# Biases of two linear blocks written by ScalarE into their PSUM bank, in an expert loop on one core

## The chip, the cores and the metric

The kernel runs on one core of one Trainium2 chip. The metric is the device time of one execution in microseconds (us), the median of several runs. One profiled execution gives the trace from which all rows below are taken. The engines are PE (TensorE; PEld its weight loads), DVE (VectorE), ACT (ScalarE), POOL (GpSimd) and SP (which here only issues DMAs); 16 DMA engines serve all queues.

## The reference

One decoder layer on 512 tokens of width 1024: a state-space mixer and a retention mixer are merged by gates, and a mixture of experts follows. The part that the change touches is the expert network:

```python
logits = ht @ router_w + router_b
top_vals, top_idx = lax.top_k(logits, TOP_K)          # 4 of 32 experts for each token
gates = softmax(top_vals)
# for each block of 128 rows that go to expert e:
gu = xb @ w1[e] + b1[e]                               # 1024 -> 2048, gate and linear columns interleaved
x_glu = minimum(gu[..., ::2], 7.0)
x_lin = clip(gu[..., 1::2], -7.0, 7.0)
y = (x_glu * sigmoid(1.702 * x_glu) * (x_lin + 1.0)) @ w2[e] + b2[e]
```

Each row of y is scaled by its gate and added to its token.

## The kernel before

**Stages.** A trunk (projections, mixers, output projection) takes the first part of the run; routing follows; then a loop over items. An item is one expert with up to 128 rows. Here the 32 experts give 32 items, 31 in the loop and a last one written apart (`last_item`). Each engine has its own copy of the loop, and semaphores tie the copies together.

**One item on PE.** The weights of an expert come in 12 chunks of 1 MB (`EC` = 12): 8 of the first matrix, 4 of the second. They pass in the order of `BODY`: two chunks for the first linear block (L0), two for the second gate block (G1), two for the second linear block (L1), two for the first half of the down projection (D0), two for the next item's first gate block (G0), and two for the second half of the down projection (D1). Products are done in float32r with the operands split in a rounded high part and a remainder: ACT rounds a chunk (`round_chunk`, L967), DVE subtracts (`split_chunk`, L1338), and PE does 12 products of 128x128 by 128x512 for a chunk (L1803, L1804, L1807). ACT rounds three chunks ahead of PE, DVE splits two chunks ahead.

**Banks.** The gate blocks accumulate in PSUM bank 0, the linear blocks in bank 1, the down projection in banks 6 and 7, and the transposes of the rows in banks 4 and 5. Each of the four blocks of an item begins with a bias product (`bias`, L1795), which opens the accumulation: `pick`, a 128x128 selection of the item's expert, times the bias rows of all experts, held in two parts in `b1_hl`. DVE reads bank 1 with the clamp of `combine` (L1422), ACT reads bank 0 (`gated`, L1001).

**Loads.** SP issues the chunk loads in order into a ring of 12 slots: `load(e, i, c)` waits until PE has used chunk c of item i - 1, which frees the slot, and issues the load of chunk c of item i (L520). ACT rounds that chunk when PE has used the chunk four places ahead of it, so eight chunks after the issue.

**Rows.** POOL gathers the rows of the next item from memory by an indirect DMA (L724) into `xe`, and scatters results with addition (L740). Its order for an item is: gather for item i + 1, copy of the index (L736, which waits for that gather), scatter of item i when ACT has written both halves of the results (`results`, L1008), fetch of the next gate (L730), and for the next item a copy (L721) and the next gather. PE transposes the gathered rows ahead of D0 (`rows`, L1785).

**Between the stages.** SP writes the layer's rows and running sums out, loads the first item's chunks by name (`first_load`), and waits for the first gather. ACT does the exponentials of the gates, rounds the first chunks (`round_first`), and sends the gates out.

Of the kernel before, what the change touches and what calls it, by code (L numbers as in the profile page):

```python
# [19 lines left out]
ACT = mybir.ActivationFunctionType  # L20
AX = mybir.AxisListType

P = 128
D = 1024
SEQ = 512
NT = SEQ // P
# [31 lines left out]
NC5 = 512  # L58
KQ = 4
# [116 lines left out]
def build(nc, x, pos, wt, we, par, s5bc, s5cc, b1, b2, rw, g_ffn, g_fin, cst, dmask, out):  # L176
# [4 lines left out]
    with ExitStack() as ctx:  # L181
# [10 lines left out]
        def rounded(name, where, start, *shape):  # L192

            return nc.alloc_sbuf_tensor_at(name, [P, *shape], F32R, offset=place[where] + 4 * start)

        def sem(name):
            return ctx.enter_context(nc.semaphore(name))
# [81 lines left out]
        b1_hl = rounded("b1_hl", "big1", 0, 2 * DFF)[:, :]  # L279
        x_hi, x_lo = (rounded(f"x_{n}", "big2", i * D, KD, P) for i, n in enumerate(("hi", "lo")))  # L280
        b1_raw = ring[:, 11, :]
        w_hi = [rounded(f"w_hi{i}", f"big{3 + i // 2}", (i % 2) * CH, CH)[:, :] for i in range(N_HI)]
        u_t, l_t, a_t = (big[0][:, CH + i * NC5:CH + (i + 1) * NC5] for i in range(3))
        a_hi, a_lo = (rounded(f"a_{n}", "big2", (2 + i) * D, FT, P) for i, n in enumerate(("hi", "lo")))
# [97 lines left out]
        get_ready, put_ready = sem("get_ready"), sem("put_ready")  # L382
        index_seen = sem("index_seen")
        b1_zero, b1_in, b1_ready = sem("b1_zero"), sem("b1_in"), sem("b1_ready")
        b1_one, b1_rounded = sem("b1_one"), sem("b1_rounded")
        pick_ready = sem("pick_ready")
        w_rounded, w_split, w_used = sem("w_rounded"), sem("w_split"), sem("w_used")
        x_full, x_rounded, x_split = sem("x_full"), sem("x_rounded"), sem("x_split")
        u_ready, l_ready, act_ready = sem("u_ready"), sem("l_ready"), sem("act_ready")
# [57 lines left out]
        def bc(ap, n):  # L447

            return ap.unsqueeze(2).to_broadcast([ap.shape[0], ap.shape[1], n])

        block = ctx.enter_context(nc.Block())


        @block.sync
        def _(sp):
# [29 lines left out]
            def rows_out(i):  # L485
                sp.wait_ge(h2_ready, i + 1)
                sp.dma_start(h2_dram[i * P:(i + 1) * P, 0:D], h2[:, i % 2, :]).then_inc(h2_out[i], 16)
# [19 lines left out]
                first_load(c, last)  # L507
            sums_out(NT - 1)
            rows_out(NT - 1)
            first_load(4, "wo7")  # L510
            sp.wait_ge(moved, 16)
            sp.wait_ge(gates_out, 32)
# [10 lines left out]
            def expert(i):  # L523
                return sp.value_load(item_e[0:1, bass.ds(i, 1)], min_val=0, max_val=E - 1)

            def item(i):
                now, after = expert(i), expert(i + 1)
                for c in range(HI_AHEAD, EC):
                    load(after if BODY[c][0] else now, i, c)
                for c in range(HI_AHEAD):  # L530
                    load(after, i + 1, c)

            def last_item(i):

                now = expert(i)
                before = sp.value_load(item_e[0:1, N_ITEMS:N_ITEMS + 1], min_val=E - 2, max_val=N_ITEMS - 2)
                for c in LAST[HI_AHEAD:]:
                    slot = ring_slot(FIRST + c)
                    sp.wait_ge(*done(before, c))
                    sp.dma_start(ring[:, slot, :], we[bass.ds(now, 1), BODY[c][1]].rearrange("o p n -> (o p) n"))                        .then_inc(landed[slot], 16)  # L540
                    if c == G0 - 1:
                        for v in range(3):
                            sp.dma_start(b2_s[v * E:(v + 1) * E, :], b2).then_inc(moe_in, 16)
                        sp.dma_start(gvec, g_fin.partition_broadcast(P)).then_inc(gfin_in, 16)
                sp.wait_ge(moved, i * 32 + 16)
                for t in range(NT):
                    sp.dma_start(tot[t], sum_dram[t * P:(t + 1) * P, :]).then_inc(sum_in[t], 16)
# [3 lines left out]
            for c in (G0, G0 + 1):  # L551
                slot = ring_slot(FIRST + c)
                sp.dma_start(ring[:, slot, :], we[bass.ds(second, 1), BODY[c][1]].rearrange("o p n -> (o p) n"))\
                    .then_inc(landed[slot], 16)
            for c in (D1, D1 + 1):
                slot = ring_slot(FIRST + c)
                sp.wait_ge(w_used, FIRST + c - RING + 1)
                sp.dma_start(ring[:, slot, :], we[0, BODY[c][1]]).then_inc(landed[slot], 16)
# [214 lines left out]
        def _(act):  # L773
# [163 lines left out]
                    round_chunk_t(C_OUT + 2)  # L937
            round_chunk_t(C_OUT + 3)
            act.wait_ge(b1_in, 32)
            linear = b1_raw[0:2 * E, :].rearrange("p (a t n) -> p a t n", a=2, t=2)[:, :, 1, :]  # L940
            act.activation(linear, linear, ACT.Identity, bias=ones[0:2 * E, 0:1]).then_inc(b1_one, 1)
            act.wait_ge(b1_one, 1)
            act.wait_ge(b1_zero, 1)
            act.activation(b1_hl, b1_raw, ACT.Copy).then_inc(b1_rounded, 1)
            def turned_rows(j):
# [30 lines left out]
            for i in range(NT):  # L976
                act.activation(lg[:, i, :], lg[:, i, :], ACT.Exp, bias=negm[:, i:i + 1]).then_inc(gate_exp, 1)
            round_first(2)
            def round_rows(i, h):
                act.wait_ge(x_full, i * 2 + (h + 1))  # L980
                act.activation(x_hi[:, 4 * h:4 * h + 4, :].rearrange("p k t -> p (k t)"), bank[4 + h][:, :],
                               ACT.Copy).then_inc(x_rounded, 1)
# [28 lines left out]
            def item(i):  # L1011
                for c in range(EC):
                    act.wait_ge(w_used, i * EC + (FIRST + c))
                    if c + HI_AHEAD < EC:
                        round_chunk(i, c + HI_AHEAD)
                    else:
                        round_chunk(i + 1, c + HI_AHEAD - EC)
                    if c == 4:
                        round_acts(i, 0)
                        act.wait_ge(act_ready, i * 2 + 1)  # L1020
                        gated(i, 1, G1 + 1)
                    if c == 6:
                        round_rows(i + 1, 0)
                        round_rows(i + 1, 1)
                    if c == 8:
                        round_acts(i, 1)
                    if c == 10:
                        act.wait_ge(act_ready, i * 2 + 2)
                        gated(i + 1, 0, -1)
                    if c == 11:  # L1030
                        results(i, 0)
                results(i, 1)

            def last_item(i):
                for p, c in enumerate(LAST):
                    act.wait_ge(w_used, i * EC + (FIRST + p))
                    if p + HI_AHEAD < len(LAST):
                        round_chunk(i, LAST[p + HI_AHEAD], p + HI_AHEAD)
                    if c == 4:
                        round_acts(i, 0)  # L1040
                        act.wait_ge(act_ready, i * 2 + 1)
                        gated(i, 1, G1 + 1)
                    if c == 6:
                        act.wait_ge(moe_in, 48)
                        act.activation(b2_hl, b2_s, ACT.Copy).then_inc(b2_rounded, 1)
                    if c == 7:
                        round_acts(i, 1)
                results(i, 0, True)
                results(i, 1, True)
# [464 lines left out]
        def _(pe):  # L1514
# [279 lines left out]
            def bias(b, block):  # L1794
                MM(bank[b][:, :], pick, b1_hl[:, block * NC5:(block + 1) * NC5], start=True, stop=False)  # L1795

            def products(dst, hi, lo, k0, s, i, first, final, r=None):

                w_l = w_lo[ring_slot(s if r is None else r)].rearrange("p (k n) -> p k n", k=KQ)
                w_h = w_hi[hi_slot(s)].rearrange("p (k n) -> p k n", k=KQ)  # L1800
                pe.wait_ge(w_rounded, i * EC + (s + 1))
                for k in range(KQ):
                    MM(dst, hi[:, k0 + k, :], w_h[:, k, :], start=(first and k == 0), stop=False)  # L1803
                    MM(dst, lo[:, k0 + k, :], w_h[:, k, :], start=False, stop=False)  # L1804
                pe.wait_ge(w_split, i * EC + (s + 1))
                for k in range(KQ):
                    last = MM(dst, hi[:, k0 + k, :], w_l[:, k, :], start=False, stop=(final and k == KQ - 1))  # L1807
                last.then_inc(w_used, 1)

            def gate_up(b, half, s, i):  # L1810
                products(bank[b][:, :], x_hi, x_lo, KQ * half, s, i, False, half == 1)

            def down(d, half, s, i, r=None):
                products(bank[6 + d][:, :], a_hi, a_lo, KQ * half, s, i, half == 0, half == 1, r)
# [11 lines left out]
            def last_item(i):  # L1826
                for p, c in enumerate(LAST):
                    s, half = FIRST + p, c % 2
                    if c == L0:
                        bias(1, 1)  # L1830
                    if c == G1:
                        pe.wait_ge(u_ready, i * 2 + 1)
                        bias(0, 2)
                    if c == L1:
                        transpose_acts(i, 0)
                        bias(1, 3)
                    if c == D0:
                        pe.wait_ge(a_split, i * 2 + 1)
                    if c == D1:
# [23 lines left out]
            def item(i):  # L1863

                for c in range(EC):
                    s, half = FIRST + c, c % 2
                    if c == L0:
                        bias(1, 1)
                    if c == G1:
                        pe.wait_ge(u_ready, i * 2 + 1)  # L1870
                        bias(0, 2)
                    if c == L1:
                        transpose_acts(i, 0)
                        bias(1, 3)
                    if c == D0:
                        rows(i * 32 + 32)
                        pe.wait_ge(a_split, i * 2 + 1)
# [16 lines left out]
                    else:  # L1894
                        down(half, 1, s, i)

            pe.wait_ge(first_ready, 1)
            rows(16)
            b = start("tb0")
# [117 lines left out]
```

## Time and profile before

| | us |
|---|---|
| median of 3 runs | 1648.22 (1648.14 to 1648.82) |
| the profiled execution | 1647.2 |
| its span, from the first to the last instruction | 1645.4 |
| PE busy | 1605.0 (98% of the span) |
| DVE busy | 1286.0 (78%) |
| ACT busy | 1029.7 (63%) |
| POOL busy | 487.7 (30%) |

Busy time is the time in which an engine has an instruction in work. Matmuls overlap in the pipeline, so the rate of PE is read from the distance of their starts. The DMA share is the mean busy share of the 16 DMA engines; the landing of a DMA is the time from its issue to the semaphore that tells of it.

### The profile page before, as it was taken

The numbers are of one execution on the slowest core, as the hardware profiler recorded it, in microseconds if no ns is written. First come the engines' busy times: TensorE is split into PE (matmuls) and PEld (weight loads), VectorE is DVE, ScalarE is ACT, GpSimd is POOL, SyncE is SP. The second block draws the span as 40 slices with busy tenths as digits, with TensorE's granted clock in tenths as the row PEclk, the third lists the DMA queues.
The fourth block names the chain that finished last, engine by engine and source line by source line (L and its number), as shares of the span: only waits on it lengthen the run. The fifth ranks groups of instructions, "written<-read, shape, count | busy, mean of one in ns | idle before, by whom it ended". The sixth has DMA issues, their size and how long they took to land.

```text
span 1645.4 us, 23201 instructions
## 1 busy us (share of the span) xinstructions
PE 1605.0 (98%) x7833; PEld 1336.0 (81%) x7833; DVE 1286.0 (78%) x1035; ACT 1029.7 (63%) x835; POOL 487.7 (30%) x393
## 2 busy tenths in 40 slices
PE   6999999999979999999999999999999999999997
PEld 5899888878857888888888888888888888888885
DVE  5644541265578899999899999899999899999986
ACT  4232232253337777777777777777777777777774
POOL 3969993000011322222222222232222232222220
PEclk9999999999989999999999999999999999999999
DMA  5231122235359999999999999999999999999992
GB/s 224 79 107 52 52 103 77 77 128 205 115 202 411 367 368 373 374 368 362 376 367 370 366 372 371 369 371 372 368 368 367 369 374 372 365 375 362 385 324 103
DMA packets 76612, 473.46 MB, mean 288 GB/s; under 512 B 14187, under 2 KB 14323, under 8 KB 23008
## 3 DMA queue, kind: packets, MB, share of 16 engines
q1 hardware_dynamic: 64544, 450.27, 71.5%
q0 software_dynamic: 9104, 16.87, 4.2%
q10 hardware_dynamic: 2928, 5.83, 1.0%
q8 instruction: 25, 0.41, 0.1%
q14 instruction: 11, 0.09, 0.0%
HBM read 465.72 MB, written 22.74 MB: 297 GB/s over the span
## 4 chain that ended last, share of the span: by engine, by line
PE 91%; DVE 4%; DMA 3%; issue 1%; POOL 1%; ACT 1%; POOLq 0%; DVEq 0%; ACTq 0%
PE bank L1803 20%; PE bank L1804 20%; PE bank L1807 20%; PE bank L1542 16%; PE bank L1562 3%; PE bank L1753 2%; DMA big<-h_rows,get 2%; PE bank L1785 2%; PE bank L1795 2%; PE bank L1791 2%; PE bank L1644 1%; DVE w_lo L1092 1%; PE bank L1633 1%; DMA ring<-wt 1%; PE bank L1742 0%
## 5 line engine op out<-in xcount | busy, mean ns | idle before, releaser
L1338 DVE TENSOR_TENSOR w_lo<-ring,w_hi 128x2048 fp32r<-128x2048 f32 x380 | 864.2, 2288 | 67.2 <-ACT w_hi L967 61.5
L967 ACT ACTIVATE w_hi<-ring 128x2048 fp32r<-128x2048 f32 x379 | 727.5, 1920 | 261.6 <-PE bank L1807 261.5
L1803 PE MATMUL bank<-w_hi,x_hi 128*128 128x512 f32 x1024 | 399.8, 390 | 0.3 <-DVE x_lo L1351 0.3
L1804 PE MATMUL bank<-w_hi,x_lo 128*128 128x512 f32 x1024 | 399.7, 390 | 0.0
L1807 PE MATMUL bank<-w_lo,x_hi 128*128 128x512 f32 x1024 | 274.2, 390 | 0.0
L1804 PEld LDWEIGHTS bank<-w_hi,x_lo 128*128 128x128 f32 x1024 | 192.3, 188 | 40.9
L1807 PEld LDWEIGHTS bank<-w_lo,x_hi 128*128 128x128 f32 x1024 | 192.3, 188 | 40.2
L1803 PEld LDWEIGHTS bank<-w_hi,x_hi 128*128 128x128 f32 x1024 | 192.5, 188 | 39.1 <-DVE x_lo L1351 0.8
L740 POOL DMA_INDIRECT sums<-big,put x31 | 49.7, 1604 | 564.2 <-ACT big L1008 564.2
L1803 PE MATMUL bank<-w_hi,a_hi 128*128 128x512 f32 x512 | 202.5, 395 | 0.0
L1804 PE MATMUL bank<-w_hi,a_lo 128*128 128x512 f32 x512 | 199.7, 390 | 0.0
L1807 PE MATMUL bank<-w_lo,a_hi 128*128 128x512 f32 x512 | 137.2, 390 | 0.0
L1092 DVE TENSOR_TENSOR w_lo<-ring,t_hi 128x2048 fp32r<-128x2048 f32 x31 | 80.0, 2579 | 64.7 <-ACT t_hi L802 64.7
L1542 PE MATMUL bank<-h_hi,t_hi 128*128 128x512 f32 x288 | 120.0, 417 | 5.8 <-DVE h_lo L1113 5.0
L736 POOL COPY put<-get_i 128x1 int32 x31 | 54.8, 1768 | 237.4 <-DMA big<-h_rows,get 237.4
L1542 PE MATMUL bank<-h_hi,w_lo 128*128 128x512 f32 x288 | 113.5, 394 | 0.0
L1542 PE MATMUL bank<-h_lo,t_hi 128*128 128x512 f32 x288 | 113.1, 393 | 0.0
L1807 PEld LDWEIGHTS bank<-w_lo,a_hi 128*128 128x128 f32 x512 | 96.1, 188 | 20.2
L802 ACT ACTIVATE t_hi<-ring 128x2048 fp32r<-128x2048 f32 x31 | 59.2, 1911 | 84.2 <-PE bank L1542 79.3
L1804 PEld LDWEIGHTS bank<-w_hi,a_lo 128*128 128x128 f32 x512 | 96.3, 188 | 19.1
L1803 PEld LDWEIGHTS bank<-w_hi,a_hi 128*128 128x128 f32 x512 | 96.2, 188 | 19.1
L730 POOL COPY gate<-big 128x1 f32 x31 | 71.1, 2294 | 0.0
(317 smaller groups left out, 2053.6 us busy)
## 6 DMA issues: line engine op xcount, KB each, us to landing
ring<-we SPq DMA_DIRECT2D x384, 1024.0 KB, 7.0
ring<-wt SPq DMA_DIRECT2D x33, 1024.0 KB, 4.9
big<-x ACTq DMA_DIRECT2D x8, 512.0 KB, 7.3
sums<-big SPq DMA_DIRECT2D x4, 512.0 KB, 2.8
h_rows<-big SPq DMA_DIRECT2D x4, 512.0 KB, 2.8
big<-dmask SPq DMA_DIRECT2D x1, 1024.0 KB, 13.1
big<-sums SPq DMA_DIRECT2D x2, 512.0 KB, 3.9
ring<-sums SPq DMA_DIRECT2D x2, 512.0 KB, 5.9
```

The costliest lines, as they stand in the source:

```text
L730: pool.tensor_copy(gate_1[:, :], xe[:, bass.ds(e + D, 1)]).then_inc(gate_here, 1)
L736: pool.tensor_copy(put_1[:, :], get_i[:, bass.ds(i, 1)]).then_inc(put_ready, 1)
L740: pool.indirect_dma_start(sum_dram, bass.IndirectOffsetOnAxis(put_1[:, 0:1], 0), ye, None, bounds_check=token_bound, oob_is_err=False, com ...
L802: act.activation(t_high(n), ring[:, t_slot(n), :], ACT.Copy).then_inc(t_rounded, 1)
L967: act.activation(w_hi[hi_slot(s)], ring[:, ring_slot(FIRST + c), :], ACT.Copy).then_inc(w_rounded, 1)
L1092: TT(w_lo[t_slot(n)], ring[:, t_slot(n), :], t_high(n).bitcast(F32), ALU.subtract)\
L1338: TT(w_lo[slot], ring[:, slot, :], w_hi[hi_slot(s)].bitcast(F32), ALU.subtract).then_inc(w_split, 1)
L1542: last = MM(b[:, :], w[:, k, cols], r[:, k, :], start=(k == 0 and n == 0), stop=(k == k_tiles - 1 and n == 2))
L1562: last = MM(b[:, a * CW:(a + 1) * CW], h[:, k, i * P:(i + 1) * P], w[:, k, :], start=(k == 0 and n == 0), stop=(k == KD - 1 and n == 2))
L1803: MM(dst, hi[:, k0 + k, :], w_h[:, k, :], start=(first and k == 0), stop=False)
L1804: MM(dst, lo[:, k0 + k, :], w_h[:, k, :], start=False, stop=False)
L1807: last = MM(dst, hi[:, k0 + k, :], w_l[:, k, :], start=False, stop=(final and k == KQ - 1))
```

## The change

The two bias products of the linear blocks are gone. In their place the bias row of the item's expert, one row of 512 numbers, is loaded by SP into all 128 partitions (`b1_lin`, two halves in the space of `uT`, one for each linear block), and ACT writes that row plus one into bank 1 (`seed`), onto which PE accumulates without opening the bank. One product whose result is overwritten (`opened`) opens bank 1 once before the loop. The addition of one to the linear columns of the bias rows, which ACT did once ahead of the loop, goes into the seed. The gate blocks keep their bias products.

SP issues the load for the second block of an item after its chunk 4, and the load for the next item's first block after chunk 9. ACT writes the seed for the second block ahead of its rounding at step 3 of an item, and the seed for the next item's first block behind its rounding at step 9.

```diff
+        b1_lin = uT.rearrange("p c t -> p (c t)")[:, 0:2 * NC5]
...
+        def seeds(i, p):
+            return seeded, i * 2 + (p + 1)
...
 (SP, between the stages)
             rows_out(NT - 1)
+            sp.wait_ge(squares, 2 * NT)
+            for p in range(2):
+                sp.dma_start(b1_lin[:, p * NC5:(p + 1) * NC5], b1[0, (2 * p + 1) * NC5:(2 * p + 2) * NC5].partition_broadcast(P))\
+                    .then_inc(lin_in[p], 16)
             first_load(4, "wo7")
...
 (SP, loop)
+            def linear_bias(e, p):
+                sp.dma_start(b1_lin[:, p * NC5:(p + 1) * NC5],
+                             b1[bass.ds(e, 1), (2 * p + 1) * NC5:(2 * p + 2) * NC5]
+                             .rearrange("o n -> (o n)").partition_broadcast(P)).then_inc(lin_in[p], 16)
             def item(i):
                 now, after = expert(i), expert(i + 1)
                 for c in range(HI_AHEAD, EC):
                     load(after if BODY[c][0] else now, i, c)
+                    if c == 4:
+                        sp.wait_ge(seeded, i * 2)
+                        linear_bias(now, 1)
+                    if c == 9:
+                        sp.wait_ge(*seeds(i, 0))
+                        linear_bias(after, 0)
...
 (ACT, ahead of the loop)
-            linear = b1_raw[0:2 * E, :].rearrange("p (a t n) -> p a t n", a=2, t=2)[:, :, 1, :]
-            act.activation(linear, linear, ACT.Identity, bias=ones[0:2 * E, 0:1]).then_inc(b1_one, 1)
-            act.wait_ge(b1_one, 1)
...
             round_first(2)
+            def seed(i, p, first=False):
+                if not first:
+                    act.wait_ge(l_ready, i * 2 + p)
+                act.wait_ge(lin_in[p], i * 16 + 16)
+                act.activation(bank[1][:, :], b1_lin[:, p * NC5:(p + 1) * NC5], ACT.Identity,
+                               bias=ones[:, 0:1]).then_inc(seeded, 1)
+            act.wait_ge(opened, 1)
+            seed(0, 0, True)
...
 (ACT, loop)
                     act.wait_ge(w_used, i * EC + (FIRST + c))
+                    if c == 3:
+                        seed(i, 1)
...
+                    if c == 9:
+                        seed(i + 1, 0)
...
 (PE)
                     if c == L0:
-                        bias(1, 1)
+                        pe.wait_ge(*seeds(i, 0))
...
                         transpose_acts(i, 0)
-                        bias(1, 3)
+                        pe.wait_ge(*seeds(i, 1))
...
+            pe.wait_ge(*emptied("xt6"))
+            MM(bank[1][:, :], ident, cst_s[:, 0:NC5], start=True, stop=True).then_inc(opened, 1)
             pe.wait_ge(first_ready, 1)
```

`last_item` is changed in the same way on SP, ACT and PE, and its rounding of `b2_s` waits for the last seed, since it shares the space of `b1_lin`.

## Rows read from the trace of the kernel before

**Rows 1.** The head of the page, and the chain that ended last by engine.

```profile
span 1645.4 us, 23201 instructions
...
PE 91%; DVE 4%; DMA 3%; issue 1%; POOL 1%; ACT 1%; POOLq 0%; DVEq 0%; ACTq 0%
```

**Rows 2.** Window of one item: length, busy by engine, clock, DMA share, GB/s.

```profile
1067.05:1102.47 35.42, 35.42 (x166) 29.40 (x165) 32.26 (x22) 27.09 (x21) 8.83 (x5) 1.00 0.99 377
```

**Rows 3.** Waits from 540 to 1600 us: total us, times, longest.

```profile
PEld bank L1785 <- DMA big<-h_rows,get: 3.5, 11, 0.6
```

**Rows 4.** Order of time, ACT and POOL, one item: start, us, instruction, idle before.

```profile
1065.54 0.69 ACT L1008 ACTIVATE big<-bank,gate 128x512 f32<-128x512 f32 x1 [0.15 <-PE bank L1807]
...
1067.05 1.60 POOL L740 DMA_INDIRECT sums<-big,put  x1 [17.91 <-ACT big L1008]
...
1073.66 1.48 POOL L724 DMA_INDIRECT big<-h_rows,get  x1 [0.81 <-POOL get L721]
```

**Rows 5.** The gathers (L724) from 540 to 1600 us.

```profile
DMA to landing us min/median/max: 8.7/8.9/9.5
```

**Rows 6.** Order of time, PE, the same item: its first products, its transposes.

```profile
1065.34 0.39 PE L1795 MATMUL bank<-b_hl,pick 128*128 128x512 f32 x1
1065.57 0.39 PE L1803 MATMUL bank<-w_hi,x_hi 128*128 128x512 f32 x1
...
1082.81 1.04 PE L1785 MATMUL bank<-cst_s,big 128*128 128x128 f32 x8
```

**Rows 7.** Groups by line, 700 to 1600 us: busy, mean ns, idle before.

```profile
L1795 PE MATMUL bank<-b_hl,pick 128*128 128x512 f32 x101 | 43.7, 433 | 0.0
...
L1008 ACT ACTIVATE big<-bank,gate 128x512 f32<-128x512 f32 x52 | 35.3, 679 | 3.9 <-PE bank L1807 2.9
```

**Rows 8.** Order of time, DVE and ACT, the same item, around the seeds' places.

```profile
1072.73 0.69 DVE L1422 TENSOR_SCALAR big<-bank 128x512 f32<-128x512 f32 x1
...
1074.15 1.92 ACT L967 ACTIVATE w_hi<-ring 128x2048 fp32r<-128x2048 f32 x1 [0.95 <-PE bank L1807]
...
1092.88 1.92 ACT L967 ACTIVATE w_hi<-ring 128x2048 fp32r<-128x2048 f32 x1 [1.10 <-PE bank L1807]
1095.52 1.92 ACT L967 ACTIVATE w_hi<-ring 128x2048 fp32r<-128x2048 f32 x1 [0.72 <-PE bank L1807]
...
1098.32 1.92 ACT L967 ACTIVATE w_hi<-ring 128x2048 fp32r<-128x2048 f32 x1 [0.40 <-PE bank L1807]
```

**Rows 9.** DMA queue of the positions' load, 9.88:10.4 and 10.4:11.0: packets, MB, share.

```profile
q10 hardware_dynamic: 93, 0.19, 107.6%
...
q10 hardware_dynamic: 32, 0.07, 77.7%
```

**Rows 10.** DMA in 1591.8:1594.3 (g_fin), and in 498:525 (full queues).

```profile
q1 hardware_dynamic: 159, 0.54, 71.4%
...
DMA packets 1657, 11.27 MB, mean 417 GB/s; under 512 B 250, under 2 KB 250, under 8 KB 317
```

**Rows 11.** Loads of chunks (L520), from 1550, 501 (first item), 784.4, 855.5 us.

```profile
DMA to landing us min/median/max: 4.7/4.8/5.2
...
DMA to landing us min/median/max: 6.4/8.1/10.9
...
DMA to landing us min/median/max: 5.8/7.6/9.4
...
DMA to landing us min/median/max: 6.6/7.0/7.7
```

**Rows 12.** Order of time, SP and PE, between the stages.

```profile
474.21 13.97 SPq L460 DMA_DIRECT2D ring<-we  x4
...
485.19 1.94 PE L1785 MATMUL bank<-cst_s,big 128*128 128x128 f32 x8 [7.26 <-DMA big<-h_rows,get]
```

More of the change, by code:

```diff
@@ L384, in build @@
         b1_zero, b1_in, b1_ready = sem("b1_zero"), sem("b1_in"), sem("b1_ready")
-        b1_one, b1_rounded = sem("b1_one"), sem("b1_rounded")
+        b1_rounded = sem("b1_rounded")
         pick_ready = sem("pick_ready")
+        lin_in = [sem(f"lin_in{p}") for p in range(2)]
+        opened, seeded = sem("opened"), sem("seeded")
         w_rounded, w_split, w_used = sem("w_rounded"), sem("w_split"), sem("w_used")
@@ L540, in last_item @@
                     sp.dma_start(ring[:, slot, :], we[bass.ds(now, 1), BODY[c][1]].rearrange("o p n -> (o p) n"))                        .then_inc(landed[slot], 16)
+                    if c == 4:
+                        sp.wait_ge(seeded, i * 2)
+                        linear_bias(now, 1)
                     if c == G0 - 1:
@@ L554, in _ @@
                     .then_inc(landed[slot], 16)
+            sp.wait_ge(*seeds(0, 0))
+            linear_bias(second, 0)
             for c in (D1, D1 + 1):
@@ L1036, in last_item @@
                     act.wait_ge(w_used, i * EC + (FIRST + p))
+                    if c == 3:
+                        seed(i, 1)
                     if p + HI_AHEAD < len(LAST):
@@ L1044, in last_item @@
                         act.wait_ge(moe_in, 48)
+                        act.wait_ge(*seeds(i, 1))
                         act.activation(b2_hl, b2_s, ACT.Copy).then_inc(b2_rounded, 1)
@@ L1795, in bias, with products, MM @@
                 MM(bank[b][:, :], pick, b1_hl[:, block * NC5:(block + 1) * NC5], start=True, stop=False)
-            def products(dst, hi, lo, k0, s, i, first, final, r=None):
+            def products(dst, hi, lo, k0, s, i, first, final, r=None, onto_seed=False):
+                def MM(*a, **k):
+                    return pe.matmul(*a, skip_group_check=onto_seed, **k)
                 w_l = w_lo[ring_slot(s if r is None else r)].rearrange("p (k n) -> p k n", k=KQ)
@@ L1810, in gate_up @@
             def gate_up(b, half, s, i):
-                products(bank[b][:, :], x_hi, x_lo, KQ * half, s, i, False, half == 1)
+                products(bank[b][:, :], x_hi, x_lo, KQ * half, s, i, False, half == 1, onto_seed=(b == 1))
             def down(d, half, s, i, r=None):
@@ L1867, in item @@
                     if c == L0:
-                        bias(1, 1)
+                        pe.wait_ge(*seeds(i, 0))
                     if c == G1:
@@ L1873, in item @@
                         transpose_acts(i, 0)
-                        bias(1, 3)
+                        pe.wait_ge(*seeds(i, 1))
                     if c == D0:
```

## The prediction

> **What bounds the kernel now.** I read the head of the page first: a span of 1645.4 us, with TensorE (PE) on 91% of the chain that ended last [rows 1]. The profiled execution took 1647.2 us, 1.8 us more than its span and 1.0 us less than the median of the runs (1648.22), so a change worked out against the execution is carried to the median unchanged. 0.2% of the median, 3.3 us, is about what a measurement of this kernel can tell from no change.
>
> Then the windows. One expert item, cut from the start of one scatter to the start of the next, lasts 35.42 us, and PE is busy for all of it; but the 16 DMA engines are busy too, with a share of 0.99 at 377 GB/s [rows 2]. About 31 such items make up two thirds of the run. So two resources are near their end at once, and the share alone doesn't say which has room. PE has none. For the DMA engines I went on to the landings of the weight loads (below).
>
> Last, the waits and the order of time, to see what holds PE up: only one wait shows, the transposes of the next item's rows (L1785) behind the gather, 3.5 us in 11 of the items [rows 3]. This small figure hides a close race. Follow one item [rows 4]: ScalarE finishes the last result (L1008) at 1065.54 + 0.69 = 1066.23; GpSimd then scatters (L740), fetches the gate, copies the index and issues the gather (L724) at 1073.66, 7.43 us later. A gather lands 8.7 to 9.5 us after its issue, 8.9 in the median [rows 5], so the rows are there 16.3 us after the result, and with some 0.1 us to start on them at 16.4. PE comes to its transposes at 1082.81, 16.58 us after the same result [rows 6]. PE is only about 0.17 us behind the data, and where the gather takes over 9.1 us PE already waits.
>
> **The change part by part.**
>
> *Removed from PE.* Two of the four bias products of each item, 64 of the 128 in all. In PE's order of time one starts at 1065.34 and the next product at 1065.57 [rows 6]: 0.23 us each, the rate at which 512-column products follow one another (the 0.43 us that the groups by line give for one is its length in a pipeline [rows 7]). 64 x 0.23 = 14.7 us, if nothing took their place. Both lie between the start of an item and its transposes of rows, and that is the stretch in which the gather runs. The gather's chain starts at the end of the item before and contains no bias product. So PE comes 0.46 us earlier to a gather that lands when it did, waits some 0.3 us there, and keeps the 0.17 us. 31 x 0.17 = 5.3 us is what is left of 14.7; what is late next is the gather.
>
> *Added to ScalarE.* 64 writes of 128x512 into the bank, with a bias operand. The nearest row is L1008, the same size with an operand of one value per partition, 0.68 us [rows 7] (taken either way; a few hundredths change nothing). They are put ahead of or behind a rounding of weights (L967). For the second linear block the seed stands before the rounding at 1074.15; the clamp that frees the bank (L1422) is over by 1073.42 [rows 8], so there is no wait for it. For the next item's first block it stands behind the rounding at 1092.88, which ends at 1094.80; 0.68 more is 1095.48, just ahead of the next rounding at 1095.52, which waits for PE anyway [rows 8]. Queued behind are the roundings, then VectorE's splits, which have two chunks in hand, and the results. The cover is thin (0.04 us, then another 0.4 us of idle time in front of the rounding at 1098.32), but it holds: nothing. If it were gone, a late L1008 would move the gather by as much, at worst 0.3 us an item, 9 us.
>
> *Added to SP and the DMA queues.* This is where I see the cost. Two loads an item, each one row of 2 KB of HBM written to all 128 partitions: 256 packets and 0.5 MB beside the 12 weight loads of 1 MB, on the same queue. SP's own waits for `seeded` are met by the time that it comes to them, since each comes after a wait for a later chunk of PE. The price of such a load: the trace has one of the same shape, the positions. In its first half (9.88 to 10.4 us) 93 packets took 107.6% of 16 engines for 0.52 us, 96 ns each; later (10.4 to 11.0) 32 packets took 77.7% for 0.6 us, 233 ns each [rows 9]. It begins fast and slows while all engines read one row. The load of g_fin, one row of 4 KB to all partitions behind weight loads, shows it too: 0.54 MB took 71.4% of the engines for 2.5 us, 302 GB/s of their time, where full queues of weight loads reach 417 [rows 10]. So the slowing doesn't belong to the start of the kernel. I take the middle of the two, 165 ns: 256 x 165 / 16 = 2.64 us of all engines per item; bounds 1.54 (96 ns) and 3.73 (233 ns).
>
> How much room have the engines? Landing of a weight load: 4.7 us when nothing is ahead (from 1550), 7.0 in the usual item. After a slow scatter it peaked at 9.4 us (from 784) and two items later at 7.7 [rows 11]: at least 0.85 us recovered per item, more if the level of 7 was reached before. I take 1.4 us of room per item; bounds 0.35 (the share of 0.99) and 3.4 (a whole item at 417 GB/s would need 35.42 x 377 / 417 = 32 us).
>
> So an item asks 35.42 - 1.4 + 2.64 = 36.66 us of the DMA engines, where PE and the gather would do it in 35.25: 1.41 us too much. It isn't felt at once: the ring holds twelve chunks, and a load issued when its slot is freed is rounded eight chunks later, 8 x 2.95 = 23.6 us, against a landing of 7.0. The loads may fall back by 16.6 us. (The first item begins with a peak of 10.9 us [rows 11], which takes up to 4 us of that; the three chunks that ScalarE is ahead of PE give about as much back.) That lasts 16.6 / 1.41 = 12 items, 0.17 us each faster: -2.0 us. The other 19 run at the DMA engines' pace: 19 x 1.24 = +23.6 us. What is late next is ScalarE's rounding, then PE.
>
> *Start.* The removed ScalarE addition to the bias rows lay off the path. The two first loads go out ahead of the weight load at 474.21; they push it by some 2.6 us into the first gather, whose landing PE awaits at 485.19 [rows 12]. A gather's spread is 0.8 us [rows 5]; I take half, +0.4 us (0 to 0.8). The opening product falls into PE's wait of 7.26 us there: nothing.
>
> Sum: -2.0 + 23.6 + 0.4 = +22.0 us; 1647.2 becomes 1669.2, and the median 1648.2 becomes 1670.
>
> On the DMA limit there is a rule of the Trainium skill, in DMA: Bandwidth & Descriptors, section Where 436 GB/s comes from: from HBM to SBUF the memory's limit of about 358 GB/s per core binds, not the ports' 435. The rows disagree, as 417 GB/s was held for 27 us [rows 10], and the sum goes by them. By the rule there would be no room at all; that is the third rival.
>
> **The rivals.** *The loads are hidden.* If a bias packet costs 96 ns, or the room is 2.4 us, the excess is at most 1.54 - 1.4 + 0.17 = 0.31 us an item, 9.6 us in all, inside the 16.6 us of the ring. Then only the gather decides: -5.3 + 0.4, 1643, or up to 1648 where the added traffic makes gathers land 0.1 to 0.2 us later. For it: the fast half of the positions' load, and engines that read ahead. Against it: the slow half. It turns at an excess of 16.6 / 31 = 0.54 us, a packet of 111 ns.
>
> *The whole 14.7 us arrive*, 1634: this needs gathers that land 0.3 us sooner as well, and nothing in the change moves them.
>
> *No room at all.* With the share of 0.99 taken as it stands (0.35 us of room), the excess is 2.46 us, the ring is used up in 7 items, and 24 items at +2.29 give 1702. By the page's 358 GB/s the loop would have been at its limit already. Against it: the recovery from 9.4 to 7.7 us.
>
> *ScalarE is late* with the results: +9 us, 1657, without waits for weights.
>
> **How the numbers follow.** The forecast (the bias loads overload the DMA engines, ScalarE ends up waiting for weights) 0.55; hidden 0.31, of which 0.09 below 1644.9 and 0.22 within 3.3 us of the present time; the whole gain 0.04; no room 0.07; ScalarE late 0.03. Faster 0.09 + 0.04 = 0.13, same 0.22, slower 0.65. The likeliest case by itself spans 1655 to 1695 (packets of about 130 to 220 ns, with 1.4 us of room). For the whole, 1643 to 1695 leaves out the full gain, the case without room and the ends of the rest.
>
> **What would show it.** Per item 2 fewer products on PE, and a growing wait of L1785's weight loads for the gather, some 0.3 us in nearly every item of the first third: that shows the first step. Landings of weight loads that climb item by item from 7 us to well over 20, and then idle time of ScalarE's L967 that ends with the landing of `ring`, with items of 36 to 37 us: that shows the second. Landings that stay under 20 us would prove it wrong, and bring 1643 to 1648. A bias load's packets can be priced directly from the DMA share. ScalarE's L1008 more than 0.1 us later after PE's last product would show the thin cover gone.

## The result and the profile after

The changed kernel takes 1635.14 us (median of 4 runs, 1634.31 to 1636.96) against 1648.45 us (4 runs, 1648.14 to 1648.82): ratio 0.9918, 95% interval 0.9907 to 0.993. It is 13.3 us faster, where 1670 us was forecast and the range began at 1643. The profiled execution took 1634.31 us with a span of 1632.3.

The head of the changed kernel's page and its chain [rows 1]; then its busiest DMA queue (packets, MB, share of 16 engines):

```profile
span 1632.3 us, 23391 instructions
...
q1 hardware_dynamic: 73760, 467.05, 72.9%
...
PE 88%; DVE 4%; DMA 4%; issue 1%; POOL 1%; ACT 1%; POOLq 0%; DVEq 0%; ACTq 0%
```

One item from scatter to scatter, and the whole loop, in the changed kernel (columns as in [rows 2]):

```profile
1061.07:1096.07 35.00, 35.00 (x164) 28.91 (x163) 32.17 (x22) 28.25 (x23) 8.30 (x5) 1.00 1.02 394
540.00:1560.00 1020.00, 1019.42 (x4715) 843.20 (x4715) 937.64 (x613) 822.62 (x641) 243.33 (x147) 1.00 1.00 389
```

The loop in the kernel before:

```profile
540.00:1580.00 1040.00, 1039.67 (x4812) 861.28 (x4811) 946.75 (x617) 794.16 (x587) 251.92 (x148) 1.00 0.98 370
```

An item is 35.00 us instead of 35.42, with two instructions of PE fewer and ScalarE 1.2 us busier; the queues move 389 GB/s instead of 370 and keep up. The loop's own arithmetic: the transposes of the first item start at 485.2 us in both kernels, those of the last item 12.8 us sooner (1566.66 against 1579.44), and what follows is 0.4 us shorter. Over 30 items the mean from one item's transposes to the next fell from 35.47 to 35.06 us. So the gain is the whole of the two products (0.45 us an item) but for some 0.04 us.

Order of time of one item in the changed kernel [rows 4, 6], DVE's split shown too: start, us, instruction, idle before:

```profile
1059.35 0.39 PE L1843 MATMUL bank<-w_hi,x_hi 128*128 128x512 f32 x1
1059.55 0.69 ACT L1044 ACTIVATE big<-bank,gate 128x512 f32<-128x512 f32 x1 [0.23 <-PE bank L1843]
...
1061.07 1.60 POOL L768 DMA_INDIRECT sums<-big,put  x1 [18.09 <-ACT big L1044]
...
1062.08 4.52 DVE L1381 TENSOR_TENSOR w_lo<-ring,w_hi 128x2048 fp32r<-128x2048 f32 x2 [1.00 <-ACT w_hi L992]
...
1064.90 1.74 POOL L749 COPY get<-get_i 128x1 int32 x1 [0.49 <-POOL gate L758]
...
1067.45 1.48 POOL L752 DMA_INDIRECT big<-h_rows,get  x1 [0.81 <-POOL get L749]
...
1076.38 1.09 PE L1828 MATMUL bank<-cst_s,big 128*128 128x128 f32 x8
```

The same two engines in the kernel before, a little ahead of its gather, with the rounding that the split waits for; then the loop's first index copy, made at a moment when no split runs:

```profile
1068.56 1.92 ACT L967 ACTIVATE w_hi<-ring 128x2048 fp32r<-128x2048 f32 x1 [0.53 <-PE bank L1807]
...
1070.52 2.29 DVE L1338 TENSOR_TENSOR w_lo<-ring,w_hi 128x2048 fp32r<-128x2048 f32 x1 [0.16 <-ACT w_hi L967]
...
1070.89 1.96 POOL L721 COPY get<-get_i 128x1 int32 x1 [0.49 <-POOL gate L730]
...
496.57 0.18 POOL L721 COPY get<-get_i 128x1 int32 x1 [1.14 <-issue]
```

Here is what the prediction didn't see. The result ends at 1059.55 + 0.69 = 1060.24 and the gather is issued 7.21 us later; before, it was 7.43 us [rows 4]. The difference lies in GpSimd's copy of the index, 1.74 us instead of 1.96. That copy of one number per partition starts when it can and ends with VectorE's split: before, the split ends at 1072.81 and the copy at 1072.85; after, 1066.60 and 1066.64. In the traces of the two kernels each of the 60 such copies between 535 and 1580 us ends 0.04 us behind a split, where the same copy without a split beside it took 0.18 us. The Trainium skill has the rule in SBUF — State Buffer, section Who interferes with whom: a VectorE instruction with two inputs in SBUF contends with a GpSimd instruction that reads SBUF, through a read port that the two share. The split has two such inputs, and the 60 ends agree. The split waits for ScalarE's rounding, the rounding for PE's chunk, and that chunk stood behind the first bias product. So the gather's chain did contain one of the two products that were removed.

What PE waits for from 540 to 1580 us in the changed kernel [rows 3]:

```profile
PEld bank L1828 <- DMA big<-h_rows,get: 6.6, 19, 0.7
```

The landings of its gathers, then of its weight loads early and late in the loop [rows 5, 11]:

```profile
DMA to landing us min/median/max: 8.6/8.8/9.3
...
DMA to landing us min/median/max: 7.0/9.3/11.2
...
DMA to landing us min/median/max: 8.8/11.8/13.9
```

PE now waits for the gather in 19 items instead of 11, yet only 6.6 us in all (of its weight loads; what that costs an item is measured below). Weight loads land in 9.3 us (540 to 760 us) and 11.8 us (1400 to 1560), against 6.8 and 7.1 before: the queues are fuller, and the longest landing between 540 and 1600 us, 13.9 us, is far from the 23.6 us at which the prediction has the ring used up.

Groups of the changed kernel from 700 to 1600 us (busy, mean ns, idle before): the roundings, the seeds, the results, the bias products left [rows 7].

```profile
L992 ACT ACTIVATE w_hi<-ring 128x2048 fp32r<-128x2048 f32 x309 | 592.6, 1918 | 139.4 <-PE bank L1843 134.3
...
L1009 ACT ACTIVATE bank<-uT,cst_s 128x512 f32<-128x512 f32 x52 | 35.5, 683 | 28.2 <-PE bank L1843 28.2
L1044 ACT ACTIVATE big<-bank,gate 128x512 f32<-128x512 f32 x52 | 35.3, 679 | 5.9 <-PE bank L1843 5.9
L1838 PE MATMUL bank<-b_hl,pick 128*128 128x512 f32 x51 | 22.0, 432 | 0.0
```

and the roundings in the kernel before:

```profile
L967 ACT ACTIVATE w_hi<-ring 128x2048 fp32r<-128x2048 f32 x305 | 585.5, 1920 | 209.1 <-PE bank L1807 209.0
```

ScalarE's idle time ahead of roundings fell by 69.7 us; 35.5 of that became seeds and 28.2 became the wait ahead of them. The seeds cost nothing, as predicted, at 0.68 us each.

### The profile page after: what moved, and what is told of

Its sections match the earlier page's. It is cut to its first block, busy times and chain, and to the rows that moved or that the text cites. A ratio compares the mean times of both kernels' runs of the same rounds, so it can differ in the third digit from the quotient of the medians.

```text
span 1632.3 us, 23391 instructions
## 1 busy us (share of the span) xinstructions
PE 1593.4 (98%) x7771; PEld 1323.5 (81%) x7771; DVE 1284.6 (79%) x1035; ACT 1066.7 (65%) x898; POOL 478.2 (29%) x393
## 4 chain that ended last, share of the span: by engine, by line
PE 88%; DVE 4%; DMA 4%; issue 1%; POOL 1%; ACT 1%; POOLq 0%; DVEq 0%; ACTq 0%
PE bank L1843 59%; PE bank L1585 16%; PE bank L1605 3%; DMA big<-h_rows,get 3%; PE bank L1796 2%; PE bank L1828 2%; PE bank L1834 2%; PE bank L1687 1%; PE bank L1838 1%; POOL gate L758 1%; DVE w_lo L1135 1%; PE bank L1676 1%; POOL get L749 1%; DMA ring<-wt 1%; PE bank L1785 0%
```

## The experiments

All edits are against the changed kernel unless said otherwise. Two theories stood at first: that the gather's chain had been shortened by the first product (theory A), and that its own removal from PE's order was enough (the prediction's rival in which all 14.7 us arrive). They grew together into one, of **two bounds**: an item takes the longer of PE's own order, and the gather's chain.

**Loads and seeds kept, all products back** (kept_products; a seed is then overwritten by its product, and the products' biases have their ones again):

```
 if c == L0:  pe.wait_ge(*seeds(i, 0))
+             bias(1, 1)
 if c == L1:  pe.wait_ge(*seeds(i, 1))
+             bias(1, 3)
```

> The bias loads and ScalarE's seeds as in the changed kernel, but all four bias products stay on PE (they open the bank and overwrite the seed). The prediction's step (the loads overload the DMA engines): about 22 to 24 us slower than the kernel before, 1670, with landings of weight loads climbing past 20 us. Hidden loads (a bias packet of 106 ns as the changed kernel's trace has it): 1648 to 1650, landings of 9 to 12 us.

1648.59 us, ratio 1.0002 (0.9993 to 1.0011). At the old pace of an item, everything that the change adds costs nothing that can be measured, the loads above all. That refutes the overload directly.

**One block seeded alone** (first_only and second_only: the other block keeps its product, its load and seed are gone).

```
# first_only
-    pe.wait_ge(*seeds(i, 1))
+    bias(1, 3)
# second_only
-    pe.wait_ge(*seeds(i, 0))
+    bias(1, 1)
```

> Only the first linear block is seeded; the second keeps its product. Theory A (the first product stands in the chain that leads to the gather: it delays chunk 0's release, ScalarE's rounding of chunk 4, VectorE's split, and GpSimd's index copy that ends with the split): gather issued 7.2 us after the result instead of 7.43, gain 31 x 0.23 = 7 us, 1641. Theory B (the chain is untouched, only PE's slack of 0.17 us an item is gained): 7.43 us, 1643 or more.

> Only the second linear block is seeded; the first keeps its product. Theory A: the chain is not shortened (gather issued 7.43 us after the result), PE comes 0.23 us earlier and keeps 0.1 to 0.17 of it: gain 3 to 5 us, 1643 to 1645. If each product counts by itself (no race with the gather): 7 us, 1641.

First block alone 1642.99 us, 0.9967 (0.9955 to 0.9979); second alone 1647.64, 0.9991 (0.9982 to 1.0). So 5.8 and 1.2 us, which don't add up to 13.3. The waits of PE's weight loads from 540 to 1560 us say why; first of first_only, then of second_only:

```profile
PEld bank L1821 <- DMA big<-h_rows,get: 6.3, 16, 0.7
```

```profile
PEld bank L1822 <- DMA big<-h_rows,get: 12.9, 29, 1.5
```

With the second product alone gone, the first still delays the gather's issue (7.43 us after the result), and PE waits for the gather in 29 items of 30. With the first alone gone the issue comes at 7.20 us. Both gains are smaller than expected (7 us for the first, 3 to 5 for the second); the gathers landed after 9.07 us in the mean in both, against 8.99 in the kernel before. The 1.2 us are at the edge of what these runs can tell from nothing.

**The first product moved behind its first chunk**, in the kernel before (moved_product): PE does as much as before, but the split and the index copy no longer stand behind the product.

```
-    if c == L0:
-        bias(1, 1)
+    if c == L0 + 1:
+        MM(bank[1][:, :], pick, b1_hl[:, NC5:2 * NC5], start=False, stop=False)
```

> The kernel before with one edit: the bias product of the first linear block stands behind that block's first chunk instead of ahead of it. Nothing is removed, no load, no seed. Theory A: the chain gets 0.23 us shorter (gather issued 7.2 us after the result), PE's waits for the gather (3.7 us in all) go away: 1644 to 1645. Theory B: nothing moves, 1648.

1648.52 us, 1.0003 (0.9994 to 1.0012), where theory A forecast 1644 to 1645. Theory A alone is not enough. Its mechanism is there: the index copy in the moved product's trace (minimum, median, maximum ns),

```profile
L721 POOL COPY get<-get_i x30: 1714/1736/1743, 539.8 to 1567.9; 128x1 int32 x30
```

the same copy in the kernel before,

```profile
L721 POOL COPY get<-get_i x30: 1942/1964/1970, 538.9 to 1567.2; 128x1 int32 x30
```

and what PE's weight loads wait for in the moved product's trace from 540 to 1560 us:

```profile
PEld bank L1785 <- DMA big<-h_rows,get: 0.9, 1, 0.9
```

The gather is issued 0.23 us sooner, and PE has all but stopped waiting for it. But the time stays, because PE's own order is still 35.43 us long. In the kernel before PE was the bound, not the gather.

**No bias loads in the loop** (no_loads; every item is seeded with the first expert's bias rows, so the biases of the others are left out):

```
-    if c == 4:
-        sp.wait_ge(seeded, i * 2)
-        linear_bias(now, 1)
-    if c == 9:
-        sp.wait_ge(*seeds(i, 0))
-        linear_bias(after, 0)
```

> The changed kernel without the bias loads inside the loop: every item is seeded with the first expert's rows, which are loaded once. If the loads are hidden: 1634 to 1636 as the changed kernel, landings of weight loads back at 7 us; up to 2 us faster if they delay gathers. If they cost DMA time that PE feels: clearly faster, 1630 or less.

1641.66 us, 0.996 (0.9946 to 0.9973): 6.5 us slower than with the loads, which no theory had expected. The gather's landing in this kernel, and the waits of PE's weight loads:

```profile
DMA to landing us min/median/max: 8.8/9.1/9.5
```

```profile
PEld bank L1817 <- DMA big<-h_rows,get: 14.2, 29, 0.8
```

Gathers land in 9.1 us instead of 8.8, and PE waits in 29 items. Why they land later without the loads stays open (see the end).

**Rows of 4 KB instead of 2** (rows_4k: each load brings the gate block's bias as well, unused):

```
-    b1[bass.ds(e, 1), (2 * p + 1) * NC5:(2 * p + 2) * NC5]
+    b1[bass.ds(e, 1), 2 * p * NC5:(2 * p + 2) * NC5]
```

> The changed kernel with bias rows of 4 KB instead of 2 KB (the gate's columns are loaded too and not used): the same 256 packets an item, twice the bytes. If the DMA engines' room is nearly used up (landings at the end of the changed kernel's loop climb from 10 to 14 us): 1.5 to 1.8 us an item too much, the ring used up after some 9 items, 1660 to 1675, ScalarE waits for weights. If there is room left: 1635.

1658.02 us, 1.0055 (1.0041 to 1.0069), 2 us under the range expected: items stay at 35.0 us for about 15 items, not 9. Then the overload is there; ScalarE's waits from 540 to 1580 us, and the landings of all weight loads (median):

```profile
ACT w_hi L993 <- DMA ring<-we: 82.0, 79, 2.3
```

```profile
ring<-we SPq DMA_DIRECT2D x384, 1024.0 KB, 21.2
```

**The index copied early.** GpSimd copies the next gather's index as soon as the gather before has landed, so that the gather is issued 5.38 us after the result instead of 7.43 or 7.20; in the kernel before (early_before) and in the changed one (early_after):

```
-    pool.tensor_copy(get_1[:, :], get_i[:, bass.ds(i, 1)]).then_inc(get_ready, 1)
     pool.wait_ge(get_ready, i)
...
     pool.tensor_copy(put_1[:, :], get_i[:, bass.ds(i, 1)]).then_inc(put_ready, 1)
+    pool.tensor_copy(get_1[:, :], get_i[:, bass.ds(i + 2, 1)]).then_inc(get_ready, 1)
```

> The kernel before with one edit on GpSimd: the copy of the next gather's index is made right after the gather before it has landed, while GpSimd waits for results, and no longer between the scatter and the gather. The gather is issued some 2.5 us sooner. If the gather holds PE: PE's waits of 3.7 us go, 1644 to 1645. If it doesn't: 1648.

> The changed kernel with the same edit on GpSimd. If the gather still holds PE there (7.3 us of waits): 1627 to 1629. With the gather out of the way in both, the two removed products should give their whole 14.7 us against the run above. If the gather doesn't hold it: 1635.

1646.85 us, 0.999 (0.9981 to 0.9999), and 1634.06 us, 0.9909 (0.9895 to 0.9922). In neither trace does PE wait for the gather in any item from 540 to 1560 us; the rows land 1.4 and 1.1 us ahead of their transposes. So these two show PE's own order bare: 35.430 and 34.977 us an item, the same to 0.01 us in the mean and the median. Two products are worth 0.453 us, 0.227 each. Both times missed what was expected of them (1644 to 1645, and 1627 to 1629): those forecasts counted the weight loads' waits for the gather in full, but without these waits an item got only 0.04 and 0.08 us shorter, 1.2 and 2.5 us in 30 items. The two loops differ by 30 x 0.453 = 13.6 us, the two times by 12.8; single executions differ by some us ahead of the loop (over all traces the second item's transposes start at 514.1 to 519.2 us).

That gives a table. The chain is 18.84 us from the transposes to the end of the result, plus the issue, the gather's mean landing, and 0.05 us (the least time seen from landing to the transposes). All in us; "mean" is the mean from one item's transposes to the next over 30 items.

| kernel | PE's order | chain: 18.89 + issue + landing | mean | time |
|---|---|---|---|---|
| before | 35.43 | 7.43 + 8.99 = 35.31 | 35.47 | 1648.45 |
| kept products | 35.43 | 7.43 + 8.94 = 35.26 | 35.50 | 1648.59 |
| moved product | 35.43 | 7.20 + 9.05 = 35.14 | 35.46 | 1648.52 |
| first only | 35.20 | 7.20 + 9.07 = 35.16 | 35.30 | 1642.99 |
| second only | 35.20 | 7.43 + 9.07 = 35.39 | 35.44 | 1647.64 |
| no loads | 34.98 | 7.20 + 9.12 = 35.21 | 35.27 | 1641.66 |
| changed | 34.98 | 7.20 + 8.88 = 34.97 | 35.06 | 1635.14 |

The mean follows the longer of the two, and lies 0.03 to 0.1 us above it, most where they are close, as single gathers in one trace spread by 0.7 to 1.3 us. Where the gather binds in nearly every item (second only, no loads), the mean is this sum by its making, as its terms are measured; what tests the bounds is PE's order from other kernels, and the runs that follow. To test the table on cases it wasn't made from, the early copy was put into the two kernels that the gather had bound (early_second, early_no_loads); a rival was that the second product is worth little anyway, and that the loads help PE in some other way.

> Second linear block alone seeded, as in the run before, and GpSimd's index copy for the next gather made right behind the gather before, so that the gather is issued some 2 us sooner. Two bounds (an item takes the longer of TensorE's own order, 35.43 us less 0.227 us for each product that is gone, and the chain through the gather, 18.84 + 7.43 + 8.97 + 0.05 us): with the gather out of the way the item is 35.20 us, 7.0 us less in the loop than the kernel before with the early copy (1646.85), so about 1640 us, with the gather landing over 1 us ahead of the rows' transposes. Rival (this product is worth little wherever it stands, 1.2 us as measured): about 1645.6 us.

> The kernel without the bias rows' loads in the loop (it adds the first expert's bias rows throughout, so that its output is another), with the early index copy. Two bounds: the 6.5 us that it lost against the changed kernel went through the gather alone (9.12 us of landing against 8.84), so with the gather ahead the item is 34.98 us and the time that of the changed kernel with the early copy, about 1634 us (1632 to 1636). Rival (the loads help TensorE in some other way): still 6 to 7 us above it, about 1641 us.

1639.46 us, 0.9947 (0.9934 to 0.9961), with items of 35.203 us; and 1633.39 us, 0.991 (0.9895 to 0.9925), with items of 34.977 us. Both as the two bounds have it, both rivals fall. What the kernel without loads had lost, it had lost at the gather.

**A third block** (third_block, on top of early_after): the second gate block's bank is seeded too, from a third load of 256 KB, straight behind the silu that empties it.

```
+    def gate_seed(i):
+        act.wait_ge(u_ready, i * 2 + 1)
+        act.wait_ge(lin_in[2], i * 16 + 16)
+        act.activation(bank[0][:, :], b1_lin[:, 2 * NC5:3 * NC5], ACT.Copy).then_inc(seeded, 1)
...
     gated(i + 1, 0, -1)
+    gate_seed(i + 1)
...
-    pe.wait_ge(u_ready, i * 2 + 1)
-    bias(0, 2)
+    pe.wait_ge(*seeds(i, 2))
```

> The changed kernel with the early index copy, and the second gate block's bias seeded as well, straight behind the silu that empties its bank; its row is a third load of 256 KB per item. Two bounds: TensorE's order gets shorter by a third product, 34.75 us per item, about 1627 us, if the queues have room. Room by the packets' common durations (309 ns for 8 KB, 84 ns for 2 KB): 33.13 + 0.67 = 33.8 us of 34.75 per engine and item, 97%, just room, so 1627 to 1630. Rival (no room, as with rows of 4 KB, where the same sum gave 34.3 of 35.0 us, 98%): the ring's last weights come late and the time is 1640 or more. Rival (ScalarE's third seed is late for the second gate block): TensorE waits for ScalarE ahead of it and the time stays at 1634.

1644.48 us, 0.9974 (0.9963 to 0.9984): 10 us slower than with two blocks, the rival without room. Its trace shows both halves of the forecast of the changed kernel, one load later. Landings of weight loads from 540 to 700, 960 to 1100 and 1200 to 1350 us, and ScalarE's waits:

```profile
DMA to landing us min/median/max: 8.5/12.0/15.4
...
DMA to landing us min/median/max: 19.5/22.3/24.4
...
DMA to landing us min/median/max: 22.1/25.2/27.2
```

```profile
ACT w_hi L998 <- DMA ring<-we: 79.9, 94, 2.8
```

For 18 items the landings climb and nothing is felt: 34.75 us an item, a third product less. Then the ring is used up, and the items take 35.5 us (35.1 to 35.8, but for one of 37.4), the queues' own pace. Not all of the loss is the queues': here, and with rows of 4 KB, the last item's last two weight loads are issued later than in the changed kernel, behind a wait of SP for a seed (ahead of the loads of `b2_s`, which shares the space of the longer `b1_lin`), and ScalarE waits 2.7 us for these two. What follows the last transposes is 10.1 and 7.7 us longer in the two.

**The third block in the first 12 items alone** (third_part): the loops are cut in two at item 12, with the third load and seed in the first part.

```
-    with pe.Fori(0, E - 1) as i:
+    with pe.Fori(0, THIRD) as i:
+        item(i, True)
+    with pe.Fori(THIRD, E - 1) as i:
         item(i)
```

> The third seed and its load in the first 12 items alone; from item 12 on the changed kernel with the early index copy. Two bounds, with the ring as a store: with three loads the queues fall behind by some 0.75 us per item (35.5 us where they set the pace, against TensorE's 34.75), and in the run before that debt stayed without cost for 18 items, some 13 us; twelve items owe 9 us, the 19 that follow at two loads add little, so that the weights never come late, and the time is that of the changed kernel with the early copy less 12 x 0.227 = 2.7 us, about 1631 us. Rival (the queues can't hold a debt behind two loads per item either): late weights in the last items, 1636 or more. Rival (the change of loops costs TensorE its gain): 1634.

1631.59 us (1631.04 to 1632.2), 0.9895 (0.9879 to 0.9912), the fastest of all, and 2.5 us under early_after where 2.7 were expected. Landings of its weight loads from 850 to 960 us, when the third load ends, and from 1400 to 1560:

```profile
DMA to landing us min/median/max: 14.7/17.3/18.8
...
DMA to landing us min/median/max: 11.0/13.9/15.4
```

The debt of 12 items is carried, and with two loads an item the queues even pay some of it back.

## Why the prediction was wrong

**Removed from PE.** Two steps failed. The first is "The gather's chain starts at the end of the item before and contains no bias product". The first of the two products was in it, through ScalarE's rounding, VectorE's split and GpSimd's index copy, which ended with the split in each of the 60 cases. Its removal brought the gather's issue 0.23 us forward, and a mean landing of 8.88 instead of 8.99 us, whose cause is not settled, did the rest: PE keeps 0.41 of its 0.45 us an item, not 0.17. The 0.23 us a product were right (0.227), and so was the 0.17 us by which the data were ahead of PE in the median. In the mean PE's order was the longer by no more than 0.12 us, 35.43 against 35.31. The rival in which the whole gain arrives needed "gathers that land 0.3 us sooner as well, and nothing in the change moves them", and got 0.04 of the chance for that sentence. The change moved the issue by 0.23 us, and with 0.11 us of the landing that made 0.34.

**Added to SP and the DMA queues.** The second step that failed gave the forecast its sign: "So an item asks 35.42 - 1.4 + 2.64 = 36.66 us of the DMA engines". With the loads and seeds in and no product removed (kept products), no loss was measured where 22 to 24 us were forecast. Both terms were mis-sized. The packet: 165 ns taken, 103 ns in the mean in the loop (84 ns for most of the 7,680), so 1.65 us instead of 2.64 us per item; the prediction's own turn point was 111 ns. The room: 1.4 us taken. An estimate from the paces: with three loads the queues need 35.5 us, and each load costs 128 x 84 / 16 = 0.67 to 128 x 103 / 16 = 0.82 us, so they would need 33.0 to 33.5 us without any: room of 1.9 to 2.4 us in an item of 35.42. Two loads fit, three don't. The share of 0.99 [rows 2] was no measure of that: in the kernel before 8 KB packets took 339.7 ns in the mean where most took 309, in the changed one 325.1. The bias packets took 1.65 us of the engines per item, and the weight packets took 1.38 us less than before. So a part of what the share counts as busy gave way when more was queued; that this part is waiting inside the packets is likely, but not shown. The landings, which the prediction named as its test, stayed under 20 us.

The Trainium skill's rule in DMA: Bandwidth & Descriptors, section Where 436 GB/s comes from, that about 358 GB/s of the memory binds between HBM and SBUF, was set aside in the prediction by 417 GB/s in one stretch; the changed kernel's loop at 389 GB/s for 1020 us confirms that it doesn't bind here.

**What held.** ScalarE's seeds: nothing, in idle time that was there. The start: nothing that can be seen (0.4 us taken; the first transposes at 485.20 against 485.19 [rows 12], but 484.3 to 486.6 over all traces). And the ring as a store: the prediction let loads fall back until they landed 23.6 us after their issue. The third block's kernel felt nothing until its landings passed 22 us, and levelled off at 25. The step from an overload to its price was sound; it was fed with the wrong load.

## What to carry to other kernels

Where two chains race within a few tenths of a microsecond, follow each back across every engine until it meets the other: work that both share moves both, and an edit that looks lost on one may come back on the other; issuing the slower chain's DMA early is the test that shows which one binds. A DMA share near 1 doesn't tell how much more the queues can take; the landing of the loads does, as a drift per item, and a deep ring turns a small overload into a debt that may never fall due before the loop ends.

## What the runs showed of the hardware

- One row of HBM written to all 128 partitions has no fixed price. Among weight loads the median of its 2 KB packets was 84 ns; their mean was 103 ns in the changed kernel, but 159 and 122 ns where one load an item was left (first only, second only) and 89 ns with three, against 96 to 233 ns for the positions' load [rows 9]. Of the 4 KB form most took 159 ns.
- Weight packets ran shorter where more bias data was loaded: 340 and 341 ns in the mean without bias loads (before, no loads), 330 and 333 with one of 256 KB an item, 325 and 327 with two, 320 with two of 512 KB. Most take 309 ns in every kernel; what shrinks is the part over 400 ns (7.2, 6.4; 3.9, 4.4; 2.7, 3.2; 2.0%).
- GpSimd's copy of one number per partition took 0.18 us without a split of VectorE beside it. All 60 in the loops of the two traces took 1.7 to 2.0 us and ended 0.04 us behind a split. In early_before, where each copy begins just as one split hands over to the next, it took 0.18 us again.
- Not settled: why gathers of the usual issue land after 8.83 us (median) with two loads an item, and after 8.95 to 9.12 us with one or none. The difference shows on one and the same chip as well, between kept products (two loads) and first only, second only and moved product. Nor do the weight packets that it shares the engines with explain it: item by item, their mean length while the gather is under way and its landing hardly go together (correlations of -0.1 to 0.3 in the kernels with the gather issued as usual and rows of 2 KB or none).
